# Retention as items among the mixer attention's items: prompts side by side, retention's pieces ahead of the decode items

## The chip, the cores and the metric

The kernel runs on one core of a Trainium2 chip. The time is device time in microseconds of one execution of the whole program, two layers of a network. Lower is better. The five engines of the core are PE (TensorE, matmuls and transposes), DVE (VectorE), ACT (ScalarE), POOL (GpSimd, here it only issues the loads of weights) and SP (SyncE, here it only issues other DMAs). Each runs its own instruction list in order; they wait for one another by semaphores.

## The reference

Each layer is FFN, mixer, cross attention, FFN, each with a layer norm. It is computed for a prompt (256 tokens) and for a batch of 64 sample tokens in decode. The mixer is three heads' groups on the same projections, then one output projection:

```python
o_a, st = retention(aq, ak, av, state, pos, chunk)      # 4 heads
o_b = dilated_prompt(...) / dilated_sample(...)         # windowed softmax attention, 4 heads
o_c = diff_prompt(...) / diff_attend(...)               # differential softmax attention, paged cache
ya = rms_norm(o_a) * silu(g_a)
yc = rms_norm(o_c, subln_g) * (1.0 - lam_init)
x = layer_norm(DEEPNORM_ALPHA * x + concat([ya, o_b, yc]) @ w_out)
```

and retention, for one chunk, is

```python
scores = einsum('bihd,bjhd->bhij', q, k) * decay_mask
inner = einsum('bhij,bjhe->bihe', scores, v)
cross = einsum('bihd,bhde->bihe', q, S) * q_decay
S_new = S * chunk_decay + einsum('bjhd,bjhe->bhde', k * k_decay, v)
out = inner + cross
```

So retention depends on the projections alone, and not on the softmax attention. It has no softmax: its scores are only multiplied by a table. The prompt starts from a state of zero; the samples read a state (S) and write a new one.

## The kernel before, in words

The work of a layer on PE is: FFN 1, the projections, `attention` over the 16 items of MIXER, `retention`, the output projection (`project(1, H_OUT)`), the keys and values of the memory, `attention` over the cross items, and FFN 2.

An item is (kind, number). There are four of each kind. "diff_dec" and "win_dec" are the sample tokens' differential and windowed attention over a cache: wide items, with 1088 and 832 keys per row, whose keys and values come over SP's DMA queue in pairs of transfers. "win_pro" and "diff_pro" are the prompt's: narrow items, with all their operands in SBUF. Each item passes PE (scores), DVE (maxima, with the bias), ACT (exponentials), for prompts DVE again (normalise), PE (transposes of the probabilities), ACT (copies of them to SBUF), PE (values), DVE (outputs).

The table MIXER (L72) sets the order on every engine. PE runs, for item i: scores of i+1, transposes of i, values of i (L923). DVE runs maxima of i+1, outputs of i, normalise of i+1 (L1633); ACT runs copies of i, exponentials of i+1 (L1203). So an item is always one ahead with its scores. The order is diff_dec 0, win_pro 0, win_pro 1, diff_dec 1, win_pro 2, diff_dec 2, win_pro 3, diff_dec 3, then four times diff_pro g, win_dec g. Decode items have their scores in PSUM banks 0 to 2 (L793, L802), the others in banks 3 and 4 (L810, L811). Transposes are L545, the decode items' values L881, those of win_pro L884 and of diff_pro L889.

`retention` (PE L936, DVE L1652, ACT L1232) begins when all items are done: it turns queries and keys (L545, L945, L949), forms four heads' scores (L959) and values (L970 to L972), the samples' scores (L977) and values (L983, L985), the prompt's new state (L991), and the samples' new states (L996, added on DVE at L1688). It also sums the decode items' own outputs (L1003, L1006). Then DVE takes the root mean squares, scales the heads (L1696 and L1710 on), PE transposes y (L545, two banks in turn), ACT and DVE split the result in a high and a low part (L1253, L1723), and the output projection starts (L578).

SP issues the loads of the decode items' keys and values. The buffers go in pairs, and a pair is loaded when the values of the item that had the buffer are done (semaphore o_psum). POOL issues the weights' loads into a ring of slots; the four slots of the output projection are loaded when the values of win_dec 3 are done, since until then the window keys lie there. TensorE's clock is granted at one of two levels, 1.2 and 2.4 GHz; the profile has the mean over a stretch as PEclk, from 0.5 to 1.0.

Of the kernel before, what the change touches and what calls it, by code (L numbers as in the profile page):

```python
# [26 lines left out]
F32 = mybir.dt.float32  # L27
# [6 lines left out]
P = 128  # L34
# [37 lines left out]
MIXER = [("diff_dec", 0), ("win_pro", 0), ("win_pro", 1), ("diff_dec", 1), ("win_pro", 2), ("diff_dec", 2),  # L72
         ("win_pro", 3), ("diff_dec", 3)] + [(k, g) for g in range(4) for k in ("diff_pro", "win_dec")]
CROSS = [(k, g) for g in range(4) for k in ("cross_dec", "cross_pro")]
ITEMS = MIXER + CROSS
NI = len(ITEMS)
BATCHES = [{"diff_dec": 3, "win_dec": 2}.get(k, 1) for k, _ in ITEMS]
BEFORE = [sum(BATCHES[:i]) for i in range(NI)]
NB = sum(BATCHES)
DECODE = [k[-3:] == "dec" for k, _ in ITEMS]  # L80
PROMPTS = [DECODE[:i + 1].count(False) for i in range(NI)]
SCORES_AT = [0 if d else 3 for d in DECODE]


DVE_STEPS = 99

CHUNK_DECAY = [float(np.float32(np.exp(DT * np.log1p(-2.0 ** (-5.0 - h))))) for h in range(HX)]

# [18 lines left out]
def build(nc, a, o):  # L107
    ctx = ExitStack()
    with ctx:
# [64 lines left out]
        pt = sb("pt", [1, DB * NPG], I32)  # L174
        ps = ctx.enter_context(nc.psum_tensor("ps", [P, 8, 512], F32))
# [38 lines left out]
        kd = arena[:, 0:512].rearrange("p (g h d) -> p g h d", g=2, h=HX)  # L214
        qTp = arena[:, 512:1024].rearrange("p (c t) -> p c t", c=2)
        kTp = arena[:, 1024:1536].rearrange("p (c t) -> p c t", c=2)
        qTs = arena[0:64, 1536:1792].rearrange("p (h t) -> p h t", h=HX)
        kTs = arena[0:64, 1792:2048].rearrange("p (h t) -> p h t", h=HX)
        qx = arena[:, 2048:3072].rearrange("p (h g t) -> p h g t", h=HX, g=4)
        aT = [arena[:, 3072:3456], arena[:, 3456:3840]]  # L220
        aTs = arena[0:NS, 3840:4096].rearrange("p (h t) -> p h t", h=HX)
        kx = fm[:, :, :].rearrange("p a b -> p (a b)")[0:NS, 0:2048].rearrange("p (h g d) -> p h g d", h=HX, g=DB)
        sq = fm[:, :, :].rearrange("p a b -> p (a b)")[:, 0:768]
# [74 lines left out]
        e_done = signal("e_done", NI)  # L298
# [3 lines left out]
        o_psum = signal("o_psum", NI)  # L302
        xv_psum = signal("xv_psum", 4)
        xv_done = signal("xv_done", 4)
        o_done = signal("o_done", NI)
        rt_psum = signal("rt_psum", 4)
        rt_act = signal("rt_act", 2)
        rt_dve = signal("rt_dve", 2)
        k_decayed = signal("k_decayed", 1)
        ra_psum = signal("ra_psum", 5)  # L310
        ra_done = signal("ra_done", 5)
# [1662 lines left out]
```

## Time and profile before

| what | value |
|---|---|
| three runs | 1862.1, 1866.9 and 1869.56 us; median 1866.9 |
| profiled execution | 1871.24 us, of it the program's span 1869.6 |
| PE busy | 1743.7 us, 93% of the span |
| DVE, ACT busy | 927.0 us (50%), 667.6 us (36%) |
| chain that ended last, by engine | PE 84%, DVE 6%, DMA 5%, ACT 3% |
| mixer's items, layer 0 | 359.66 to 449.31 us of the span |
| retention and what follows to the output projection, layer 0 | 449.31 to 495.67 us |

The profile has one execution. "Busy" is the time in which an engine executes; on PE, matmuls overlap a little, and a matmul at the low clock counts longer. The larger part of the span are the FFNs and projections, which the change doesn't touch. In a timeline a row is a run of like instructions: its start, how long it took, the line of the kernel, the tiles out<-in with one instruction's shape, and, if the engine was idle ahead of it, for how long, and what released it. A window's row sums the engines' busy times in a stretch.

### The profile page before, as it was taken

The page shows a single profiled execution, that of the slowest core. Times are in us where ns is not written, and L with a number is a line of the kernel's source. Part 1 is how long each engine was busy: PE and PEld are TensorE (multiplying, and loading weights), DVE is VectorE, ACT ScalarE, POOL GpSimd, SP SyncE. Part 2 cuts the span into 40 slices and gives each one's busy share as a digit, 9 for nine tenths or more (in the row PEclk, how much of TensorE's full clock was granted, in tenths as well). Part 3 has the DMA queues.
Part 4 walks back from the last instruction along what each step waited for, and adds up shares of the span by engine and source line. Part 5 has one row for each costly group of instructions (what it writes and reads, how often), then busy time and mean ns, then how long its engine had stood idle before and what let it go on. Part 6 is the DMA issues. An engine that isn't in the chain of part 4 may idle for free.

```text
span 1869.6 us, 29845 instructions
## 1 busy us (share of the span) xinstructions
PE 1743.7 (93%) x12302; PEld 1595.1 (85%) x12302; DVE 927.0 (50%) x1497; ACT 667.6 (36%) x929; POOL 114.8 (6%) x220
## 2 busy tenths in 40 slices
PE   7999999977899799999999999997779988999997
PEld 6999999745789589999999999985468876999997
DVE  5545354534564464553464544554545533645534
ACT  3432233333253243333243332423423432433323
POOL 0000100000000000001100001000000000000010
PEclk9999999988799999999999999998979998999998
DMA  7433464588136633433434434538742564334342
GB/s 244 149 143 131 145 221 151 175 311 318 71 137 202 256 150 135 157 134 133 165 130 139 154 124 150 223 130 299 301 196 102 187 225 192 110 142 157 127 142 75
DMA packets 62898, 319.40 MB, mean 171 GB/s; under 512 B 8922, under 2 KB 11354, under 8 KB 37706
## 3 DMA queue, kind: packets, MB, share of 16 engines
q0 software_dynamic: 31104, 205.53, 31.0%
q1 hardware_dynamic: 31690, 112.36, 16.1%
q8 instruction: 79, 1.29, 0.3%
q14 instruction: 25, 0.20, 0.0%
HBM read 307.08 MB, written 10.79 MB: 170 GB/s over the span
## 4 chain that ended last, share of the span: by engine, by line
PE 84%; DVE 6%; DMA 5%; ACT 3%; issue 1%; SPq 1%; DVEq 0%; ACTq 0%
PE ps L578 21%; PE ps L580 21%; PE ps L579 21%; PE ps L545 4%; PE ps L694 2%; PE ps L696 2%; PE ps L695 2%; DMA ring<-in_wkv 2%; PE ps L881 1%; DMA ring<-in_ckv 1%; DVE bn L1413 1%; PE ps L908 1%; PE ps L692 1%; PE ps L691 1%; DMA cache<-in_ckv 1%
## 5 line engine op out<-in xcount | busy, mean ns | idle before, releaser
L578 PE MATMUL ps<-x_high,w_high 128*128 128x320 f32 x1408 | 437.3, 311 | 1.6 <-DVE w_low L1358 1.6
L579 PE MATMUL ps<-x_low,w_high 128*128 128x320 f32 x1408 | 436.2, 310 | 0.0
L580 PE MATMUL ps<-x_high,w_low 128*128 128x320 f32 x1408 | 436.1, 310 | 0.0
L1069 ACT ACTIVATE w_high<-ring 128x2048 fp32r<-128x2048 f32 (+1 forms) x152 | 256.8, 1691 | 469.9 <-PE ps L580 468.8
L1358 DVE TENSOR_TENSOR w_low<-ring,w_high 128x2048 fp32r<-128x2048 f32 (+1 forms) x152 | 305.7, 2011 | 140.2 <-ACT w_high L1069 140.0
L578 PEld LDWEIGHTS ps<-x_high,w_high 128*128 128x128 f32 x1408 | 265.4, 188 | 3.6 <-DVE w_low L1358 2.6
L579 PEld LDWEIGHTS ps<-x_low,w_high 128*128 128x128 f32 x1408 | 265.3, 188 | 0.0
L580 PEld LDWEIGHTS ps<-x_high,w_low 128*128 128x128 f32 x1408 | 265.3, 188 | 0.0
L514 POOL DMA_DIRECT2D ring<-in_w x216 | 114.6, 531 | 1718.1 <-PE ps L580 1233.7
L578 PE MATMUL ps<-h_high,w_high 128*128 128x320 f32 x704 | 219.9, 312 | 0.0
L580 PE MATMUL ps<-h_high,w_low 128*128 128x320 f32 x704 | 217.5, 309 | 0.0
L579 PE MATMUL ps<-h_low,w_high 128*128 128x320 f32 x704 | 217.4, 309 | 0.0
L1365 DVE TENSOR_TENSOR m_low<-ring,m_high 128x1024 fp32r<-128x1024 f32 x110 | 134.7, 1225 | 150.2 <-ACT m_high L1118 150.2
L1118 ACT ACTIVATE m_high<-ring 128x1024 fp32r<-128x1024 f32 x112 | 118.3, 1060 | 248.9 <-PE ps L580 140.6
L1389 DVE TENSOR_TENSOR gate<-gate,ps 128x320 f32<-128x320 f32 x88 | 43.0, 488 | 252.0 <-PE ps L580 252.0
L579 PEld LDWEIGHTS ps<-h_low,w_high 128*128 128x128 f32 x704 | 132.3, 188 | 0.0
L578 PEld LDWEIGHTS ps<-h_high,w_high 128*128 128x128 f32 x704 | 132.2, 188 | 0.0
L580 PEld LDWEIGHTS ps<-h_high,w_low 128*128 128x128 f32 x704 | 132.1, 188 | 0.0
L578 PE MATMUL ps<-x_high,m_high 128*128 128x320 f32 x384 | 123.2, 321 | 4.5 <-DVE x_low L1726 4.0
L580 PE MATMUL ps<-x_high,m_low 128*128 128x320 f32 x384 | 120.8, 315 | 0.0
L579 PE MATMUL ps<-x_low,m_high 128*128 128x320 f32 x384 | 120.8, 315 | 0.0
L1422 DVE SCALAR_TENSOR_TENSOR xT<-ps,xT 128x320 f32<-128x320 f32 x64 | 31.3, 488 | 109.6 <-PE ps L580 109.6
(287 smaller groups left out, 2440.9 us busy)
## 6 DMA issues: line engine op xcount, KB each, us to landing
ring<-in_w POOLq DMA_DIRECT2D x152, 1024.0 KB, 5.1
ring<-in_w POOLq DMA_DIRECT2D x64, 704.0 KB, 4.2
cache<-in_dkv SPq DMA_DIRECT2D x64, 256.0 KB, 6.1
ring<-in_dkv SPq DMA_DIRECT2D x64, 256.0 KB, 4.2
cache<-in_ckv SPq DMA_DIRECT2D x8, 2048.0 KB, 10.5
ring<-in_ckv SPq DMA_DIRECT2D x8, 2048.0 KB, 7.8
cache<-in_wkv SPq DMA_DIRECT2D x8, 1536.0 KB, 9.0
ring<-in_wkv SPq DMA_DIRECT2D x8, 1536.0 KB, 7.9
```

Source lines behind the costliest of these rows:

```text
L514: pool.dma_start(ring[:, r, 0:n], a[name][bass.ds(l * (a[name].shape[0] // L) + idx, 1)].rearrange("a p c -> (a p) c")).then_inc(w_ready[r ...
L545: return nc.tensor.transpose(out, in_, ident[0:in_.shape[0], 0:in_.shape[0]])
L578: mm(out, wh, xh, start=first, stop=False)
L579: mm(out, wh, xl, start=False, stop=False)
L580: return mm(out, wl, xh, start=False, stop=last)
L694: mm(out, xh, wh[:, c], start=first, stop=False)
L695: mm(out, xh, wl[:, c], start=False, stop=False)
L1069: fn(w_high[:, pos % 2, 0:n], ring[:, pos % RING, 0:n], ACT.Copy).then_inc(hi_w.sem, 1)
L1118: fn(m_high[place][:, q % 2, :], ring[:, pos % RING, 1024 * (q % 2):1024 * (q % 2) + 1024], ACT.Copy)\
L1358: V.tensor_tensor(w_low[:, pos % 2, 0:n], ring[:, pos % RING, 0:n], w_high[:, pos % 2, 0:n].bitcast(F32), ALU.subtract).then_inc(lo_w.sem, 1)
L1365: V.tensor_tensor(m_low[place][:, q % 2, :], ring[:, pos % RING, 1024 * (q % 2):1024 * (q % 2) + 1024], m_high[place][:, q % 2, :].bitcast ...
L1389: V.tensor_tensor(h, h, ps[:, 2 * (j % 2) + 1:2 * (j % 2) + 2, 0:T], ALU.mult).then_inc(prod_done.sem, 1)
```

## The change

Retention becomes 13 further items of MIXER: ret_turn and ret_rows (queries and keys turned), ret_head 0 to 3 (a head's scores and values, prompt), ret_dec (the samples' scores and values), ret_new (the prompt's new state), ret_state 0 to 3 (the samples' new states) and diff_own (the sum of the diff decode items' own outputs). They are the PLAIN items: no exponentials, no transposes, and values for ret_head and ret_dec only. On PE their matmuls stand where scores stand, on DVE they stand where maxima stand (`plain`). The scores go to banks 3 and 4, as those of the prompts. ACT reads the values of ret_head and ret_dec, with the squares (`rows`).

```diff
-MIXER = [("diff_dec", 0), ("win_pro", 0), ("win_pro", 1), ("diff_dec", 1), ("win_pro", 2), ("diff_dec", 2),
...
+MIXER = [("diff_dec", 0), ("win_pro", 0), ("win_pro", 1), ("ret_turn", 0), ("diff_dec", 1), ("win_pro", 2), ("win_pro", 3),
...
 # PE
                 def attention(first, end, before_transposes=None):
...
-                        transposes(i, first)
+                        if SOFT[i]:
+                            transposes(i, first)
...
-                        values(i, first)
+                        if i == 0 or OUTS[i] > OUTS[i - 1]:
+                            values(i, first)
 # PE, scores (some of the kinds)
+                    elif kind == "ret_head":
+                        r = 64 * (n % 2)
+                        q, k = qTp[r:r + 64, n // 2, :], kTp[r:r + 64, n // 2, :]
+                        mm(ps[:, 3, 0:256], k[:, 0:128], q, start=True, stop=True)
+                        last = mm(ps[:, 3, 256:384], k[:, 128:256], q[:, 128:256], start=True, stop=True)
+                    elif kind == "ret_state":
+                        pe.wait_ge(kx_built.sem, kx_built.upto(l, n + 1))
+                        for h in range(HX):
+                            last = mm(ps[:, 3, P * h:P * h + P], view(kx[:, h, 0, 0:1], [[1, P]]),
+                                      tmat(0, NS, 2, 512 + P * h, P), start=True, stop=True)
 # PE, values
+                    if kind in ("ret_head", "ret_dec"):
+                        pe.wait_ge(m_done.sem, m_done.upto(l, i + 1))
+                        pe.wait_ge(o_done.sem, o_done.upto(l, OUTS[i] - 1))
...
 # PE, behind the items
+                def merge():
+                    pe.wait_ge(o_done.sem, o_done.upto(l, OUTS[NM - 1]))
                     for c in range(2):
                         for n in range(4):
-                            last = mm(ps[:, 0, 256 + NS * c:256 + NS * c + NS], own_w[n][:, P * c:P * c + P], token_w[:, n, :],
+                            last = mm(ps[:, 5, NS * c:NS * c + NS], own_w[n][:, P * c:P * c + P], token_w[:, n, :],
...
-                    pe.wait_ge(ya_done.sem, ya_done.upto(l, 1))
-                    for i, c in enumerate((0, 1, 2, 3, 6, 7)):
-                        if i == 4:
+                    for i in range(6):
+                        if i < 4:
+                            pe.wait_ge(ya_done.sem, ya_done.upto(l, i + 1))
+                        elif i == 4:
                             pe.wait_ge(y_done.sem, y_done.upto(l, 1))
-                        if i >= 2:
-                            pe.wait_ge(y_low.sem, y_low.upto(l, i - 1))
 # SP, ahead of cross_pair(0) where they stood behind it
+                sp.wait_ge(m_done.sem, m_done.upto(l, scored("ret_new", 0)))
+                sp.dma_start(layer_of(o["s_pro"], l), view(s_pro, [[1, 512]])).then_inc(out_st.sem, 16)
+                sp.wait_ge(m_done.sem, m_done.upto(l, scored("ret_state", 3)))
+                sp.dma_start(layer_of(o["s_dec"], l), view(s_dec, [[1, 2048]])).then_inc(out_st.sem, 16)
                 cross_pair(0)
 # POOL
                     if pos == POS_MIX + HEAD:
-                        pool.wait_ge(o_psum.sem, o_psum.upto(l, after("win_dec", 3)))
+                        pool.wait_ge(o_psum.sem, o_psum.upto(l, given("ret_dec", 0)))
+                        load(name, pos % RING, pos, index[name], out_slot)
+                        pos, index[name] = pos + 1, index[name] + 1
+                        continue
+                    elif pos == POS_MIX + HEAD + 1:
+                        pool.wait_ge(o_psum.sem, o_psum.upto(l, given("win_dec", 3)))
 # DVE, in place of maxima
+                    if kind == "ret_turn":
+                        V.tensor_copy(view(qTp, [[1, 512]]), ps[:, 3, :])
+                        return V.tensor_scalar(view(kTp, [[1, 512]]), ps[:, 4, :], 0.125, None, ALU.mult)
...
+                    if kind == "ret_state":
+                        if n == 0:
+                            dve.wait_ge(o_psum.sem, o_psum.upto(l, given("ret_dec", 0)))
+                        for h in range(HX):
+                            last = V.scalar_tensor_tensor(s_dec[:, n, h, :], s_dec[:, n, h, :], CHUNK_DECAY[h],
+                                                          ps[:, 3, P * h:P * h + P], ALU.mult, ALU.add)
+                        return last
 # DVE, behind it
+                        elif kind == "ret_state" and n < 3:
+                            spread_keys(n + 1)
 # host
-    nc = _bacc.Bacc("TRN2", target_bir_lowering=False, num_devices=1)
+    nc = _bacc.Bacc("TRN2", target_bir_lowering=False, num_devices=1, dynamic_dma_scratch_size=2048)
```

What was in `retention` on ACT and DVE is spread over the items: the copies of the turned queries and keys go from ACT to DVE, the keys of the states are spread a quarter at a time (`spread_keys`, one 64x512 operation in place of one of 64x2048), and the squares of the prompt's diff heads are taken behind diff_pro 3. `merge` on DVE is what remains behind the last item: a reciprocal, the twelve scalings (now from SBUF, with a signal to PE after each head), the four operations on the diff heads, a copy, and the low parts. Retention's buffers move to a new tensor `spare` and to one that is free at that time, and the first weight slot of the output projection has a place of its own in `spare`, loaded when ret_dec's values are done. The projection waits for the low parts of y one after the other (y_low) in place of all of them. The waits of the items count outputs and exponentials by OUTS and EXPS, since plain items don't have both. The scratch for descriptors of POOL's DMAs is set to 2048 bytes, which makes room for `spare`.

The order of the items is now: diff_dec 0, win_pro 0, win_pro 1, ret_turn, diff_dec 1, win_pro 2, win_pro 3, ret_rows, diff_dec 2, diff_pro 0, diff_pro 1, ret_new, diff_dec 3, diff_pro 2, ret_head 0, diff_own, win_dec 0, ret_head 1 to 3, win_dec 1, ret_dec, diff_pro 3, ret_state 0, win_dec 2, ret_state 1 to 3, win_dec 3.

On PE, before, from the scores of diff_dec 1 to its transposes (L793 its scores, L810 and L811 a prompt's scores, L545 transposes, L884 and L885 the values of win_pro):

```order
L793 MATMUL ps<-ring,qd 32x512 [waits kv_ready3,kv_ready2,m_done]
L793 MATMUL ps<-ring,qd 32x512 x7
L793 MATMUL ps<-fm,qd 32x64 x4
L545 MATMUL ps<-ident,arena 128x128 [waits t_done,p_done]
L545 MATMUL ps<-ident,arena 128x128 x2
L884 MATMUL ps<-arena,hid 64x256 [waits o_done,t_done]
L885 MATMUL ps<-arena,hid 64x128
L810 MATMUL ps<-fm 128x128 [waits m_done]
L811 MATMUL ps<-fm 128x256
L545 MATMUL ps<-ident,arena 128x128 [waits t_done,e_done]
```

The transposes and values of win_pro 1 stand between diff_dec 1's scores and its transposes, with the scores of win_pro 2 behind them. In the changed program PE has, at the same place (L818 the scores of diff_dec 1, L871 and L872 a prompt's scores, L566 transposes, the first two rows of them being ret_turn, L964 and L965 the values of win_pro):

```order
L566 MATMUL ps<-ident,hid 128x128 [waits m_done]
L566 MATMUL ps<-ident,hid 128x128 x7
L566 MATMUL ps<-ident,arena 128x128 [waits t_done,p_done]
L566 MATMUL ps<-ident,arena 128x128 x2
L964 MATMUL ps<-arena,hid 64x256 [waits o_done,t_done]
L965 MATMUL ps<-arena,hid 64x128
L818 MATMUL ps<-ring,qd 32x512 [waits kv_ready3,kv_ready2,m_done]
L818 MATMUL ps<-ring,qd 32x512 x7
L818 MATMUL ps<-fm,qd 32x64 x4
L871 MATMUL ps<-fm 128x128 [waits m_done]
L872 MATMUL ps<-fm 128x256
L566 MATMUL ps<-ident,arena 128x128 [waits t_done,e_done]
```

What moved: the transposes and values of win_pro 1 are now ahead of diff_dec 1's scores, with ret_turn ahead of them, and between the scores and the transposes of diff_dec 1 only the scores of win_pro 2 are left. It is so at the other decode items too, with a prompt's or a retention item's scores there.

On DVE, before, behind the last item (L1600 is the output of win_dec 3, all below it is retention):

```order
L1600 SCALAR_TENSOR_TENSOR gate<-ps,weights,heads_w 128x256 [waits o_psum,dve_step]
L1656 TENSOR_TENSOR arena<-hid,kdec 128x256 [waits out_prj]
L1656 TENSOR_TENSOR arena<-hid,kdec 128x256
L1658 TENSOR_TENSOR fm<-hid,kmask 64x2048
L1661 COPY arena<-ps 64x256 [waits rt_psum]
L1662 TENSOR_TENSOR arena<-ps,qdec 128x1024
L1665 TENSOR_SCALAR arena<-ps 64x256 [waits rt_psum]
L1668 TENSOR_TENSOR arena<-ps,decay 128x256 [waits ra_psum]
```

Some 60 more operations follow until the projection. In the changed program, at the same place (L1666 is the same output, L1740 the scalings, of which there are twelve):

```order
L1666 SCALAR_TENSOR_TENSOR gate<-ps,weights,heads_w 128x256 [waits o_psum,dve_step]
L1735 RECIPROCAL small<-small 128x24 [waits rsd_done]
L1740 SCALAR_TENSOR_TENSOR tok<-tok,small,hid 128x128 [waits dve_step]
L1740 SCALAR_TENSOR_TENSOR tok<-tok,small,hid 128x128
L1740 SCALAR_TENSOR_TENSOR tok<-tok,small,hid 64x128
```

What moved: between the last output and the scalings a reciprocal is left, the rest of retention's operations stand among the items.

## Rows read from the trace of the kernel before

**Rows 1.** Busy times by window: us, each engine's busy (count), PEclk, DMA share, GB/s.
```profile
359.66:449.31 89.65, 64.50 (x880) 40.26 (x880) 39.03 (x164) 34.69 (x97) 0.00 (x0) 0.90 0.87 329
449.31:495.67 46.36, 35.97 (x211) 28.14 (x211) 24.84 (x68) 11.71 (x39) 2.12 (x4) 0.71 0.37 149
1272.69:1407.01 134.32, 100.26 (x1090) 68.99 (x1090) 63.84 (x231) 46.57 (x136) 2.12 (x4) 0.84 0.71 271
359.66:377.10 17.44, 13.42 (x136) 7.55 (x140) 7.73 (x29) 5.99 (x15) 0.00 (x0) 0.80 0.95 341
```

**Rows 2.** Timeline of PE, first turns: start, us, line, op, count, [idle before <-releaser].
```profile
359.66 1.92 PE L793 MATMUL ps<-cache,qd 128*32 128x512 f32 x16 [0.49 <-issue]
...
364.96 1.07 PE L545 MATMUL ps<-ident,arena 128*128 128x128 f32 x8 [2.41 <-ACT arena L1179]
...
366.93 3.52 PE L881 MATMUL ps<-cache,arena 128*32 128x128 f32 x64 [0.36 <-ACT arena L1191]
...
370.73 0.48 PE L810 MATMUL ps<-fm 64*128 64x128 f32 x2
...
374.31 3.24 PE L793 MATMUL ps<-ring,qd 128*32 128x512 f32 x16
```

**Rows 3.** Timeline of PE, diff_dec 2 beside win_pro 2, and the next scores.
```profile
386.09 1.92 PE L793 MATMUL ps<-cache,qd 128*32 128x512 f32 x16 [0.94 <-DMA cache<-in_dkv]
...
391.28 1.09 PE L545 MATMUL ps<-ident,arena 128*128 128x128 f32 x8 [0.39 <-ACT arena L1179]
...
393.29 1.95 PE L881 MATMUL ps<-cache,arena 128*32 128x128 f32 x64 [0.36 <-ACT arena L1191]
395.17 0.42 PE L881 MATMUL ps<-hid,arena 64*32 64x128 f32 x8
400.46 3.64 PE L793 MATMUL ps<-ring,qd 128*32 128x512 f32 x16 [4.87 <-DMA ring<-in_dkv]
```

**Rows 4.** Timeline of PE, the pairs of diff_pro and win_dec.
```profile
411.36 0.42 PE L881 MATMUL ps<-hid,arena 64*32 64x128 f32 x8
...
415.72 0.39 PE L891 MATMUL ps<-hid,arena 128*128 128x64 f32 x2
...
430.65 1.50 PE L802 MATMUL ps<-cache,qw 128*32 128x512 f32 x16 [0.80 <-DMA cache<-in_wkv]
...
435.00 0.98 PE L545 MATMUL ps<-ident,arena 128*128 128x128 f32 x7
...
438.21 0.42 PE L881 MATMUL ps<-hid,arena 64*32 64x128 f32 x8
...
441.25 0.32 PE L802 MATMUL ps<-fm,qw 128*32 128x64 f32 x8
...
444.26 0.98 PE L545 MATMUL ps<-ident,arena 128*128 128x128 f32 x7 [0.74 <-ACT arena L1179]
```

**Rows 5.** Timeline of PE in the tail, retention.
```profile
462.37 0.64 PE L970 MATMUL ps<-hid,arena 128*128 128x128 f32 x2
...
472.83 0.43 PE L983 MATMUL ps<-hid,arena 64*64 64x128 f32 x2
...
474.12 1.91 PE L991 MATMUL ps<-hid,arena 128*64 128x128 f32 x16
...
479.72 1.51 PE L1003 MATMUL ps<-hid,token_d 128*64 128x256 f32 x6
```

**Rows 6.** Timeline of DVE in the tail.
```profile
450.38 2.28 DVE L1658 TENSOR_TENSOR fm<-hid,kmask 64x2048 f32<-64x2048 f32 x1
...
477.23 3.48 DVE L1688 SCALAR_TENSOR_TENSOR s_dec<-s_dec,ps 128x128 f32<-128x128 f32 x16
...
480.96 3.18 DVE L1696 SCALAR_TENSOR_TENSOR tok<-ps,small,hid 128x128 f32<-128x128 f32 x12
...
485.68 0.68 DVE L1710 TENSOR_TENSOR tok<-tok,small 128x512 f32<-128x512 f32 x1
...
487.99 1.21 DVE L1365 TENSOR_TENSOR m_low<-ring,m_high 128x1024 fp32r<-128x1024 f32 x1
```

More of the change, by code:

```diff
@@ L356, in entry, with given, scored, slot @@
             return place[:, base + at:base + at + w]
-        def after(kind, g):
+        def given(kind, g):
+            return OUTS[ITEMS.index((kind, g))]
+        def scored(kind, g):
             return ITEMS.index((kind, g)) + 1
+        def slot(pos):
+            return out_slot if pos == POS_MIX + H_OUT // 2 else ring[:, pos % RING, :]
         def half_done(eng, l, q):
@@ L458, in cross_pair @@
                         if g == 0 and b2 == 0:
-                            sp.wait_ge(o_psum.sem, o_psum.upto(l, after("win_dec", 2)))
+                            sp.wait_ge(o_psum.sem, o_psum.upto(l, given("win_dec", 2)))
                         elif g == 1:
@@ L1201, in copies, with rows @@
                         last.then_inc(t_done.sem, 1)
+                def rows(i):
+                    kind, n = ITEMS[i]
+                    act.wait_ge(o_psum.sem, o_psum.upto(l, OUTS[i]))
+                    if kind == "ret_head":
+                        for g in range(2):
+                            fn(scrap[g], ps[:, 7, P * g:P * g + P], ACT.Square, accum_out=small[:, 12 + 4 * g + n:13 + 4 * g + n])
+                        last = fn(ytok[:, 0:2, P * n:P * n + P], ps[:, 7, 0:2 * P].rearrange("p (g e) -> p g e", g=2), ACT.Copy)
+                    else:
+                        for h in range(HX):
+                            fn(lp[0:NS, P * h:P * h + P], ps[0:NS, 7, P * h:P * h + P], ACT.Square, accum_out=small[0:NS, 20 + h:21 + h])
+                        last = fn(ytok[0:NS, 2, 0:512], ps[0:NS, 7, :], ACT.Copy)
+                    last.then_inc(o_done.sem, 1)
                 def attention(first, end):
@@ L1205, in attention @@
                     for i in range(first, end):
-                        copies(i)
-                        if i + 1 < end:
+                        if SOFT[i]:
+                            copies(i)
+                        if i + 1 < end and SOFT[i + 1]:
                             exponentials(i + 1)
+                        if ITEMS[i][0] in ("ret_head", "ret_dec"):
+                            rows(i)
                         if i + 2 == NI:
@@ L1547, in maxima @@
                         V.tensor_reduce(st[0:r1, 4:5], st[0:r1, 0:2], AX.X, ALU.max, negate=True).then_inc(m_done.sem, 1)
+                    elif kind in PLAIN:
+                        plain(kind, n).then_inc(m_done.sem, 1)
+                        if kind == "ret_turn":
+                            for g in range(2):
+                                last = V.tensor_tensor(kd[:, g, :, :], view(tmat(0, P, g, 256, 1), [[64, HX], [1, 64]]),
+                                                       view(kdec[:, g, 0:1], [[1, HX], [0, 64]]), ALU.mult)
+                            last.then_inc(k_decayed.sem, 1)
+                        elif kind == "ret_rows":
+                            spread_keys(0)
+                        elif kind == "ret_state" and n < 3:
+                            spread_keys(n + 1)
                     elif kind in ("win_pro", "diff_pro"):
```

368 lines of the change are left out of this document (165 added, 203 removed).

## The prediction

> **What bounds the kernel now.** I first split the mixer of each layer into two stretches, the stream of the 16 attention items and the tail behind it, by the busy times of the engines in given windows [rows 1]. In layer 0 the stream runs from 359.66 to 449.31, 89.65 us, and the tail (retention, heads, the transposes of y) from there to the first matmul of the output projection at 495.67, 46.36 us. Together that is 136.0 us; layer 1 takes 134.3 for the same. So the change touches 270.3 us of a span of 1869.6. In the stream PE shows 64.5 us busy, with TensorE's granted clock at 0.90; in the tail 36.0 us at 0.71. DVE is at 39.0 us of 89.65 and ACT at 34.7: neither bounds the stream. What does is the round trip of each item: scores on PE, maxima on DVE, exponentials on ACT, transposes on PE.
>
> The timeline of PE shows two kinds of turn. The first diff_dec has only a prompt's scores to run under its round trip: scores at 359.66, transposes at 364.96 after 2.41 us idle [rows 2]. From diff_dec 2 on a prompt's transposes and values also stand there: scores at 386.09, the prompt's work, transposes at 391.28 after 0.39 us, values until 395.17 + 0.42 = 395.59 [rows 3]. That pair of items took 9.5 us. The reader should keep one thing from this: **a prompt item beside a decode item costs nothing, because it lies in a wait.** The same holds behind: diff_pro and win_dec go as a pair from 430.65 to 438.21 + 0.42 = 438.63, 8.0 us [rows 4].
>
> **Part 1, the tail.** All 46.4 us of retention leave it except the scaling and the transposes of y. Behind the last decode item there remain, as one chain on DVE: twelve scalings 3.18; the four operations on the diff heads, two of 0.7 and two of about half that, 2.2; half a weight slot's low part 1.21 [rows 6]; and some small ones (the last item's output, a reciprocal, a copy, the first low part of y), which I put at 1.6 together as an estimate. Sum **8.2 us**. The y transposes now go to six banks and no longer wait for the two that were reused, so PE stays off this chain. The gain is 46.4 - 8.2 = 38.2 us per layer. One cover can fail: weight slots 1 to 3 of the output projection are still loaded only behind win_dec 3, and the project comes 38 us sooner. I take it at nothing, because slot 0 (a buffer of its own, loaded sooner) must be used up first; should they be late by a us or so, that is 2 us in both layers.
>
> **Part 2, the stream without the clock.** The new order puts the prompts in pairs beside one another and a retention item (which has no transposes) ahead of nearly every decode item. On PE the scores of a decode item are then followed by the scores of one more item, and at once by its own transposes. So each decode item has the bare round trip of the first one, and each prompt its own turn.
> - diff_dec: scores to transposes 364.96 - 359.66 = 5.3 [rows 2]; transposes to the end of the values 395.59 - 391.28 = 4.3 [rows 3]; 9.6 each. That is as long as the pair in before.
> - win_dec: 1.6 scores, a wait from 441.57 to 444.26 = 2.7 if nothing is taken out of it, and 3.6 (the same remaining work as from transposes to 438.63) = 7.9 each [rows 4]. Also as long as the pair.
> - Four and four: 38.4 + 31.6 = **70.0**.
> - Prompts on their own: win_pro took 374.31 - 370.73 = 3.6 behind a decode item [rows 2], of which I put 0.5 down to the clock: 3.1. diff_pro 0 took from 411.36 + 0.42 = 411.78 to 415.72 + 0.39 = 416.1 [rows 4]: 4.3. Four of each: 29.6, of which I take **29**, since the last one has a decode item's scores ahead of it. Their scores lie in another item's wait, their transposes and values don't.
> - Retention: those that lie in the prompts' or decodes' waits cost nothing (ret_turn, ret_rows, ret_new, and the scores of ret_head 1, ret_dec and ret_state 1). Not hidden: diff_own, six of whose eight matmuls took 1.51, 2.0 [rows 5], and the values of head 0, 0.7; five more pieces of the heads at about 0.65 (at half clock the values of one head run from 462.37 in pieces of 0.64; halved) 3.3; ret_dec's values, four heads of 474.12 - 472.83 = 1.3, 5.2, and about 1.3 for the wait on its mask and scores [rows 5]; ret_state 2 and 3, each behind DVE's quarter of 3.48 and of 2.28, 1.44 [rows 6], 3.0. Sum **15.5**.
> - The waits for pages and windows (4.87 us at 400.46 the longest [rows 3]) go: the items are further apart than before, and the loads are released by the same items. If they stay, 4.9 per layer comes back.
>
> Together 70.0 + 29 + 15.5 = **114.5 us at full clock**. Two added costs I take at nothing: the copies that move from ACT to DVE (DVE is under half busy), and the two state stores, now ahead of the cross-attention loads on SP's queue. Each store waits for a retention item there, and what is queued behind it is a load that is needed only after the projection. Without that slack it is a few us once.
>
> **Part 3, the clock.** This is the term that decides, and it can't be read directly. In the stretch without the prompts' cover, 359.66 to 377.10, the granted clock was 0.80 [rows 1]: with two levels, 1.2 and 2.4 GHz, 40% of the time at 1.2. There diff_dec's values took 3.52 us against 1.95 later, and the next scores 3.24 against 1.92 [rows 2, 3]: 2.9 us lost in 7.0 us of low clock, 0.41 per us. Over all of the old stream 0.90 means 17.9 us low, and the losses that I can point to (these and 3.64 against 1.92 at 400.46) are 4.6, 0.26 per us. I take 0.33. Which clock will the new stream have? It is made of turns like that first stretch, and of retention's work, whose tail had 0.71. I take **0.80**, the nearest row: length X = 114.5 + 0.4 x 0.33 x X, so X = 114.5 / 0.868 = **131.9 us**. With 0.90 (20% low) it is 114.5 / 0.934 = 122.6, with 0.71 (58% low) 114.5 / 0.809 = 141.5.
>
> The sum: layer 0, 131.9 + 8.2 - 136.0 = +4.1; layer 1, +5.8. Together +9.9 us on a profiled execution of 1871.2. That one stands 4 us above the median of 1866.9, so on the median **1877 us**.
>
> By its row the clock also fell where PE hardly waited: the scores at 374.31, 3.24 us, show no idle time ahead of them, and those of the same kind behind a wait of 0.94 at 386.09 took 1.92 [rows 2, 3]. The Trainium skill, TensorE: Matmul & The Clock Gate (HAM oscillation), puts such falls down to idle gaps of PE between bursts of matmuls, with DMA waits as its example. The scores behind the DMA wait of 4.87 us agree with it (3.64 us), the scores at 374.31 don't. By that rule alone the new stream, without DMA waits, would keep its clock: that is rival A.
>
> **The rivals.**
> - A, the clock holds (the other side). Gaps in the new stream are of 2.4 us and less, and without the waits for DMA nothing longer is left. At full clock a layer's stream is 114.5 and the total 2 x (114.5 + 8.2) - 270.3 = -25 us, 1842; at the old stream's 0.90, 2 x (122.6 + 8.2) - 270.3 = -9, 1858. It decides from a stream under 127 us, which is where 8.2 + X equals the old mean of 135.2. For it: PE does retention's matmuls in waits in which it idled. Against it: the stretch of 0.80.
> - B, the clock falls as in the old tail, 0.71, since prompts and retention are chains of short matmuls between the engines: 2 x (141.5 + 8.2) - 270.3 = +29, 1896. For it: the tail's own clock. Against it: decode items still fill half of the stream.
> - C, the key waits stay, because SP's loads are released by items that come later: 2 x 4.9 on top of the forecast, 1887. Against it: two items' time lies between release and use.
>
> **How the numbers follow.** A measurement here tells about 0.5% (9.3 us) from nothing, so "same" is 1857.6 to 1876.2. The forecast (a clock between 0.76 and 0.86) has 0.55, and it straddles that bound: 0.33 same, 0.22 slower. A has 0.22 (0.20 faster, 0.02 same), B 0.15, C 0.08, both slower. Faster 0.20, same 0.35, slower 0.45. The range leaves out full clock below and the last of B above: 1850 to 1896. With cases of both signs in it, the forecast's own range is 1865 to 1885 (those two clocks give 2 x 126.2 + 16.4 - 270.3 = -2 and 2 x 136.0 + 16.4 - 270.3 = +18).
>
> **What would show it.** Right: the tail shrinks to 8 us; the stream grows to about 132 us; ahead of each decode item's transposes PE waits some 2 us for ACT; the waits for DMA in the stream are gone; the granted clock of the stream is near 0.80. Wrong: a stream under 127 us. If its clock is 0.9 or more, Part 3 failed; if the clock is 0.8 and the stream is still short, the turns of Part 2 overlap more than I hold, and the prompts' 29 us are the first to look at. A tail well over 8 us would point to the weight slots.

## The result, and the profile after

The changed kernel takes 1893.53 us (median of four runs, 1886.56 to 1901.29) against 1867.49 for the kernel before: 1.0145 of its time, with an interval of 1.010 to 1.019. It is slower, by 26 us of the medians. The profiled execution took 1894.63 us, of it the span 1893.0, 23.4 us more than the span before.

The first view of after is the one of [rows 1], busy times by window: the stream of layer 0 and the tail behind it, then layer 1 (us, busy time of each engine and count, PEclk, DMA share, GB/s).

```profile
360.40:497.52 137.12, 104.84 (x1056) 71.14 (x1056) 55.24 (x208) 41.22 (x128) 0.53 (x1) 0.79 0.60 224
497.52:505.62 8.10, 5.61 (x34) 3.88 (x35) 7.84 (x22) 4.19 (x8) 1.59 (x3) 0.92 0.99 411
1284.99:1423.27 138.28, 104.64 (x1056) 70.86 (x1056) 55.40 (x208) 41.48 (x128) 0.53 (x1) 0.79 0.59 219
1423.27:1431.38 8.11, 5.98 (x34) 4.08 (x35) 7.85 (x22) 3.98 (x7) 1.59 (x3) 0.89 0.98 414
```

The tail went from 46.4 to 8.1 us. The stream went from 89.7 to 137.1 us in layer 0. Mixer as a whole: 145.2 against 136.0 us, and 146.4 against 134.3, so 9.2 + 12.1 = 21.3 of the 23.4 us are lost here. The clock of the stream is 0.79, where it was 0.90.

The timeline of PE in layer 0 has the turns, as [rows 2] to [rows 4] had them. L818 are the scores of diff_dec 1 and 2, L566 transposes, L961 values, L859 the product of keys for ret_state 3; the last row with 2.69 us is win_dec 3.

```profile
377.95 1.92 PE L818 MATMUL ps<-ring,qd 128*32 128x512 f32 x16
...
383.15 1.09 PE L566 MATMUL ps<-ident,arena 128*128 128x128 f32 x8 [2.32 <-ACT arena L1193]
...
385.15 3.54 PE L961 MATMUL ps<-ring,arena 128*32 128x128 f32 x64 [0.36 <-ACT arena L1205]
...
397.36 3.64 PE L818 MATMUL ps<-cache,qd 128*32 128x512 f32 x16
...
404.38 1.09 PE L566 MATMUL ps<-ident,arena 128*128 128x128 f32 x8 [1.86 <-ACT arena L1193]
...
412.30 0.89 PE L566 MATMUL ps<-ident,arena 128*128 128x128 f32 x3 [1.46 <-DVE arena L1654]
...
484.11 2.05 PE L859 MATMUL ps<-hid,spare 64*128 64x128 f32 x8 [1.77 <-DVE spare L1550]
...
491.77 1.75 PE L566 MATMUL ps<-ident,arena 128*128 128x128 f32 x7 [2.69 <-ACT arena L1193]
```

Each decode item waits 1.2 to 2.7 us for ACT's exponentials, where before only the first one had 2.41 and the others at most 0.74 [rows 2 to 4]. None of PE's waits in the stream is for DMA any more. The values at 385.15 and the scores at 397.36 are at the low clock: 3.54 and 3.64 us in place of 1.95 and 1.92 [rows 3]. Summed by what PE waited for, from the start of the items to the projection (us, times, longest):

```profile
PE ps L566 <- ACT arena L1193: 16.5, 8, 2.7
PE ps L566 <- DVE arena L1654: 3.0, 2, 1.5
PE ps L961 <- ACT arena L1211: 2.9, 4, 0.8
```

The tail on DVE, which answers to [rows 6]: the scalings, the first operation of the diff heads, the half slot's low part.

```profile
498.40 3.23 DVE L1740 SCALAR_TENSOR_TENSOR tok<-tok,small,hid 128x128 f32<-128x128 f32 x12
501.56 0.68 DVE L1744 TENSOR_TENSOR tok<-tok,small 128x512 f32<-128x512 f32 x1
...
503.87 1.21 DVE L1382 TENSOR_TENSOR m_low<-spare,m_high 128x1024 fp32r<-128x1024 f32 x1
```

### The profile page after: what moved, and what is told of

It reads as the page before. It is cut to its first block, busy times and chain, and to the rows that moved or that the text cites. A ratio compares the mean times of both kernels' runs of the same rounds, so it can differ in the third digit from the quotient of the medians.

```text
span 1893.0 us, 29867 instructions
## 1 busy us (share of the span) xinstructions
PE 1765.2 (93%) x12302; PEld 1608.3 (85%) x12302; DVE 930.9 (49%) x1507; ACT 668.0 (35%) x931; POOL 115.0 (6%) x220
## 4 chain that ended last, share of the span: by engine, by line
PE 86%; DVE 6%; ACT 4%; DMA 2%; issue 1%; SPq 0%; DVEq 0%; ACTq 0%
PE ps L599 21%; PE ps L601 21%; PE ps L600 21%; PE ps L566 5%; PE ps L961 3%; PE ps L717 2%; PE ps L718 2%; PE ps L719 2%; DMA ring<-in_ckv 1%; ACT arena L1193 1%; DVE arena L1596 1%; DVE bn L1430 1%; PE ps L818 1%; PE ps L988 1%; PE ps L715 1%
## 5 line engine op out<-in xcount | busy, mean ns | idle before, releaser
L1382 DVE TENSOR_TENSOR m_low<-ring,m_high 128x1024 fp32r<-128x1024 f32 x106 | 129.9, 1225 | 150.4 <-ACT m_high L1132 150.4
L530 POOL DMA_DIRECT2D ring<-in_w x214 | 113.7, 532 | 1465.7 <-PE ps L601 1073.1
L1132 ACT ACTIVATE m_high<-ring 128x1024 fp32r<-128x1024 f32 x108 | 114.4, 1061 | 242.3 <-PE ps L601 137.6
L566 PE MATMUL ps<-ident,arena 128*128 128x128 f32 (+1 forms) x224 | 42.8, 327 | 46.3 <-ACT arena L1193 33.4
```

The source lines that it names most:

```text
L530: pool.dma_start(ring[:, r, 0:n] if dst is None else dst, a[name][bass.ds(l * (a[name].shape[0] // L) + idx, 1)].rearrange("a p c -> (a p) c")
L566: return nc.tensor.transpose(out, in_, ident[0:in_.shape[0], 0:in_.shape[0]])
L1132: fn(m_high[place][:, q % 2, :], slot(pos)[:, 1024 * (q % 2):1024 * (q % 2) + 1024], ACT.Copy)\
L1382: V.tensor_tensor(m_low[place][:, q % 2, :], slot(pos)[:, 1024 * (q % 2):1024 * (q % 2) + 1024], m_high[place][:, q % 2, :].bitcast(F32), ...
```

## The experiments

Three theories stood to be told apart. **Cover**: the loss is that prompt and decode items no longer lie in one another's waits. **Insertion**: retention's own pieces among the items are what costs, wherever the prompts stand. **Clock**: the waits cost little by themselves, and most of the loss is the low clock that comes with them.

### One part at a time: the order of the prompts, with retention behind

In both runs all 13 items of retention stand behind win_dec 3, and the diff heads' squares are taken behind ret_dec. The 16 attention items have the old order in the first and the changed one in the second.

```diff
 # old_order_behind
+MIXER = [("diff_dec", 0), ("win_pro", 0), ("win_pro", 1), ("diff_dec", 1), ("win_pro", 2), ("diff_dec", 2),
+         ("win_pro", 3), ("diff_dec", 3), ("diff_pro", 0), ("win_dec", 0), ("diff_pro", 1), ("win_dec", 1),
+         ("diff_pro", 2), ("win_dec", 2), ("diff_pro", 3), ("win_dec", 3), ("ret_turn", 0), ("ret_rows", 0),
...
 # new_order_behind
+MIXER = [("diff_dec", 0), ("win_pro", 0), ("win_pro", 1), ("diff_dec", 1), ("win_pro", 2), ("win_pro", 3),
+         ("diff_dec", 2), ("diff_pro", 0), ("diff_pro", 1), ("diff_dec", 3), ("diff_pro", 2), ("win_dec", 0),
+         ("win_dec", 1), ("diff_pro", 3), ("win_dec", 2), ("win_dec", 3), ("ret_turn", 0), ("ret_rows", 0),
...
```

Expected of the old order:

> The changed kernel with the 16 attention items in the order of the kernel before, and all 13 items of retention behind win_dec 3, one after another; the new tail stays. Cover theory (the loss is that prompts and decode items no longer cover one another): the attention items take again 88 to 90 us up to the values of win_dec 3, the 13 items about 37 at a clock like the old tail's, the tail 8 to 10, so about 135 us of mixer per layer, as in the kernel before: 1860 to 1875 us. Insertion rival (retention's pieces among the attention items are what costs): the same 88 to 90 us for the attention items; it is the next run that tells the two apart.

Expected of the new order:

> The changed kernel with the 16 attention items in the changed order among themselves (prompts in pairs), and all 13 items of retention behind win_dec 3. Only the place of the prompts differs from the run with the old order. Cover theory: the attention items take 98 us at full clock and 105 to 112 with the low clock's share, 17 to 23 more than in the old order; the whole is 35 to 45 us slower than that run: 1900 to 1915 us. Insertion rival: without retention between them the attention items take 88 to 92 us in this order too, and the whole is within 8 us of the run with the old order.

Measured: 1883.69 us (ratio 1.0099, 1.0066 to 1.0133) and 1911.94 us (1.0264, 1.0224 to 1.0304). The windows of old_order_behind, from the first scores to the end of win_dec 3, and from there to the projection, layer 0:

```profile
357.43:447.16 89.73, 67.90 (x890) 44.17 (x892) 40.88 (x167) 34.97 (x97) 0.00 (x0) 0.87 0.78 286
447.16:503.83 56.67, 45.59 (x202) 34.50 (x202) 22.47 (x64) 10.24 (x38) 2.11 (x4) 0.60 0.32 126
```

and of new_order_behind:

```profile
360.07:459.63 99.56, 68.52 (x890) 42.56 (x892) 40.66 (x167) 34.56 (x97) 0.00 (x0) 0.85 0.69 258
459.63:512.91 53.28, 42.20 (x204) 32.81 (x203) 22.47 (x64) 10.19 (x38) 2.11 (x4) 0.66 0.34 131
```

The attention items take 99.6 us in the new order and 89.7 in the old one. In layer 1 it is 101.3 and 91.1. So the prompts' move costs 10 us a layer without any retention between the items. Insertion as the only cause falls. Cover has the direction, though half of the size that I expected (17 to 23); the whole is 28 us slower than with the old order, where I had expected 35 to 45. A miss of mine is the second row of the old order: retention as items, one behind the other, with tail, takes 56.7 us where the old function took 46.4 [rows 1]. I had expected about 46, and 1860 to 1875 us for the whole. Two things differ that may account for it, and no run tells them apart: the items' scores share banks 3 and 4, one item ahead, where the old function used all eight banks; and the clock there was 0.60 against 0.71. So before anything is hidden, the item form first adds 10 to the 46 us that leave the tail.

### Filling the waits

In the changed kernel, two matmuls whose results nobody reads stand ahead of the transposes of each decode item, in its wait.

```diff
+                    if kind in FILL:
+                        if BEFORE[i] >= BEFORE[first] + 2:
+                            pe.wait_ge(t_done.sem, t_done.upto(l, BEFORE[i] - 1))
+                        for _ in range(FILL[kind]):
+                            mm(ps[:, 5 + BEFORE[i] % 2, :], ident[:], tmat(0, P, 0, 512, 512), start=True, stop=True)
                     if DECODE[i]:
                         pe.wait_ge(e_done.sem, e_done.upto(l, EXPS[i]))
```

> The changed kernel with two more matmuls (128x512, identity by projections, into the bank that the transposes overwrite next, result unused) ahead of the transposes of each mixer decode item, where PE waits 1.2 to 2.7 us for the exponentials. Two such matmuls should take 1.9 us at full clock and 3.6 at the low one. Clock theory (of the 22 us per layer above 115, most are low clock, and the low clock comes from these waits): the granted clock of the stream rises from 0.79 to 0.92 or more, the stream shrinks from 137 to 120 to 126 us, the whole to 1862 to 1875 us. Rival (the waits themselves are the loss, the clock follows from the short matmuls of prompts and retention): the clock stays below 0.85 and the added matmuls lengthen the stream, by up to 1 us per decode item: 1893 to 1910 us.

Measured: 1854.72 us, median of ten runs (1849.57 to 1874.05; ratio to before 0.9949, 0.9915 to 0.9983), 39 us less than without the matmuls. Its profile happens to be the slowest of the ten runs, 1874.05 us, and shows both cases: the stream of layer 0 and of layer 1.

```profile
358.14:480.58 122.44, 103.85 (x1088) 65.79 (x1088) 55.30 (x208) 41.22 (x128) 0.53 (x1) 0.93 0.65 242
...
1270.56:1403.09 132.53, 115.60 (x1088) 71.69 (x1088) 55.43 (x208) 41.11 (x128) 0.53 (x1) 0.83 0.60 225
```

The same instructions take 122.4 us at 0.93 and 132.5 at 0.83. Added work made the kernel faster, and the faster layer is the one with the higher clock. The clock theory stands, with two misses: the median lies below the 1862 to 1875 us expected, and in layer 1 of this slowest run the clock rose to 0.83 only, so filling the decode items' waits alone doesn't always hold it. No run put the same matmuls at another place, so it isn't shown that they must stand in the waits.

To have the length with the clock held throughout, a further run fills the waits of the prompts and of ret_state 3 too. FILL counts the matmuls ahead of an item's transposes, FILL_V names the kinds with one of 128x256 ahead of their values, and FILL_S is the width of the one ahead of ret_state 3's product.

```diff
+FILL = {("diff_dec", 0): 2, ("diff_dec", 1): 2, ("diff_dec", 2): 2, ("diff_dec", 3): 2, ("win_dec", 0): 2, ("win_dec", 1): 2, ("win_dec", 2): 2, ("win_dec", 3): 2, ("diff_pro", 0): 1, ("diff_pro", 2): 1}
+FILL_V = ("win_pro", "diff_pro", "win_dec")
+FILL_S = {("ret_state", 3): 512}
```

> The changed kernel with unused matmuls in all of the larger waits of its stream: two of 128x512 ahead of the transposes of every decode item, one ahead of those of diff_pro 0 and 2 and of the keys' product of ret_state 3, and one of 128x256 ahead of the values of every prompt item and win_dec. It is meant to measure the stream's length with the clock held, which the prediction put at 114.5 us. If that term was right and the clock is the rest: granted clock 0.96 or more, stream 113 to 118 us, 1838 to 1850 us in all. Rival (the turns themselves are longer than 114.5 by the missing 5 us per layer): with the clock at 0.96 or more the stream is 119 to 123 us, 1851 to 1860 us.

Measured: 1847.28 us (ratio 0.9893, 0.9864 to 0.9922). Stream and tail of layer 0, stream of layer 1:

```profile
356.99:473.35 116.36, 104.99 (x1118) 65.25 (x1118) 55.24 (x208) 41.22 (x128) 0.53 (x1) 1.00 0.68 251
473.35:481.46 8.11, 5.36 (x36) 3.84 (x35) 7.85 (x22) 4.44 (x9) 1.58 (x3) 1.00 1.01 429
1258.94:1375.29 116.35, 104.99 (x1118) 65.26 (x1118) 55.39 (x208) 41.24 (x128) 0.53 (x1) 1.00 0.68 251
```

A clock of 1.00, and 116.36 and 116.35 us: both layers agree to 0.01 us as soon as the clock is out of the way. What I had put at 114.5 is 116.4 (the unused matmuls included). The rival's 119 to 123 us is out. The tail of layer 1 is 8.1 as well.

### The same in the kernel before

Is the filled wait a property of the changed order? Two runs put unused matmuls in waits of the kernel before: first two of 128x512 ahead of diff_dec 0's transposes and ahead of retention's first values, and fourteen of 128x128 ahead of the third transposes of y; then also one of 128x256 ahead of the values of each prompt and win_dec (the expectation has it as two of 128x128).

```diff
+                    if i == 0:
+                        for _ in range(2):
+                            mm(ps[:, 5, :], ident[:], tmat(0, P, 0, 512, 512), start=True, stop=True)
                     if DECODE[i]:
...
+                        if h == 0:
+                            for _ in range(2):
+                                mm(ps[:, 6, :], ident[:], tmat(0, P, 0, 512, 512), start=True, stop=True)
                         pe.wait_ge(ra_done.sem, ra_done.upto(l, h + 1))
...
+                        if i == 2:
+                            for _ in range(14):
+                                mm(ps[:, 1, 0:P], ident[:], ident[:], start=True, stop=True)
```

> The kernel before, with unused matmuls in three of its waits per layer: two of 128x512 ahead of the transposes of diff_dec 0 and ahead of the first values of retention, fourteen of 128x128 ahead of the third transposes of y. If filled waits hold the clock in any order, the low-clock time of the old tail (20 and 17 us of 46) falls to under 10 us, and the whole by 8 to 14 us: 1853 to 1860 us. If the gain of the filled waits belongs to the changed order alone, within 4 us of the kernel before.

> The kernel before with the unused matmuls of before_fill and, in its stream, two more of 128x128 ahead of the values of every prompt item and of win_dec. It is meant to measure the kernel before with the clock held throughout, for comparison with the changed kernel with the clock held (124.5 us of mixer per layer in its profile). If the order of the change costs nothing but clock: granted clock of the stream 0.98 or more, mixer 121 to 124 us per layer, 1836 to 1844 us. Rival (the kernel before still has several us of low clock in its 84 us of stream): mixer under 119 us, 1826 to 1834 us, and the change would be a loss of 5 us per layer at any clock.

Measured: 1842.64 us (ratio 0.9846, 0.9799 to 0.9892) and 1842.3 us (0.9874, 0.9847 to 0.9901). Stream and tail of layer 0 and of layer 1, of before_fill and then of before_hold:

```profile
358.46:443.32 84.86, 63.10 (x884) 39.60 (x884) 38.98 (x163) 34.69 (x97) 0.00 (x0) 0.96 0.93 348
443.32:481.45 38.13, 32.48 (x243) 25.72 (x243) 24.83 (x68) 11.71 (x39) 2.11 (x4) 0.99 0.46 178
1257.89:1341.88 83.99, 62.23 (x884) 38.58 (x884) 39.11 (x163) 34.70 (x97) 0.00 (x0) 0.96 0.91 341
1341.88:1380.01 38.13, 32.49 (x244) 25.73 (x243) 24.83 (x68) 11.71 (x39) 2.11 (x4) 0.98 0.51 202
```
```profile
358.37:442.15 83.78, 66.97 (x908) 41.99 (x908) 39.15 (x163) 34.67 (x97) 0.00 (x0) 0.98 0.90 345
442.15:480.77 38.62, 33.90 (x244) 27.32 (x243) 24.83 (x68) 11.69 (x39) 2.11 (x4) 0.96 0.49 194
1258.10:1343.92 85.82, 67.66 (x908) 42.22 (x908) 39.16 (x163) 34.67 (x97) 0.00 (x0) 0.96 0.89 337
1343.92:1382.63 38.71, 33.06 (x244) 25.90 (x243) 24.84 (x68) 11.69 (x39) 2.11 (x4) 0.95 0.50 192
```

A few unused matmuls in a kernel that I took as tuned give 24 to 26 us, about twice of what I had expected of before_fill. The expectation had the old tail's low-clock time too small (20 and 17 us): at 0.71 it is 58% of 46.4, 27 us in either layer. The old tail takes 38.1 us with its clock at 0.99, in place of 46.4 at 0.71. The second run adds matmuls and gains nothing. So the mixer of the kernel before is 123.0 and 122.1 us in before_fill and 122.4 and 124.5 in before_hold, and that of the changed kernel 116.4 + 8.1 = 124.5 us in both layers. **With the clock nearly held the change gains nothing: it lies between no loss and a loss of 2.4 us a layer.** The comparison favours the changed kernel a little. Its clock was 1.00, where the kernel before had 0.95 to 0.99 in these stretches; at the price of a low clock found below (0.36 us per us) I estimate that before_fill has some 3 us more to gain in layer 0.

### Orders that give the cover back

The first of these orders came with decode items side by side or a prompt directly ahead of them, and retention's items in groups.

```diff
 # beside
+MIXER = [("diff_dec", 0), ("diff_dec", 1), ("win_pro", 0), ("win_pro", 1), ("ret_turn", 0), ("ret_new", 0),
+         ("ret_head", 0), ("ret_head", 1), ("win_pro", 2), ("diff_dec", 2), ("diff_pro", 0), ("diff_dec", 3),
...
 # beside2
+MIXER = [("diff_dec", 0), ("diff_pro", 0), ("diff_dec", 1), ("ret_turn", 0), ("ret_head", 0), ("ret_new", 0),
+         ("win_pro", 0), ("diff_dec", 2), ("diff_pro", 1), ("diff_pro", 2), ("diff_dec", 3), ("ret_rows", 0),
+         ("ret_head", 1), ("win_pro", 1), ("win_dec", 0), ("diff_own", 0), ("ret_head", 2), ("ret_head", 3),
+         ("ret_dec", 0), ("diff_pro", 3), ("win_dec", 1), ("ret_state", 0), ("ret_state", 1), ("win_dec", 2),
+         ("win_pro", 2), ("ret_state", 2), ("ret_state", 3), ("win_pro", 3), ("win_dec", 3)]
```

> The changed kernel with another order of the same 29 items: most decode items stand next to another decode item or have a prompt directly ahead of them, so that a prompt's transposes and values lie under a decode item's round trip again, and retention's items stand in groups. Cover theory: full-clock length about 104 us, with the low clock's share 107 to 112; mixer 116 to 121 us with the tail, against 135 in the kernel before: 1827 to 1842 us. Insertion rival: the stream stays at 125 us or more, as retention's 13 pieces are all in it: 1870 us or more.

Measured: 1865.7 us (ratio 0.9993, 0.9975 to 1.0011), no better than before, and far above what I expected. The timeline of PE, layer 1, the scores of diff_dec 1:

```profile
1281.06 3.48 PE L818 MATMUL ps<-ring,qd 128*32 128x512 f32 x16 [6.88 <-DMA ring<-in_dkv]
```

The keys of diff_dec 1 aren't there when diff_dec 0's scores are done. Neither theory had that. The next order puts a prompt between them, and has one directly ahead of six of the eight decode items (not seven, as the expectation counts): diff_dec 0 stands first, and win_dec 2 stands behind a retention item.

> The changed kernel with a third order of the same items. The order of the run called beside had diff_dec 0 and 1 next to one another, and its trace shows that PE then waits 6.9 to 7.7 us for the keys of diff_dec 1. Here a prompt item stands between them, seven of the eight decode items have a prompt directly ahead of them, and retention's items stand in groups ahead of those prompts. Cover theory with the key wait as the reason that beside fell short: the wait of 7 us becomes under 1, the clock of the stream is 0.90 or more, stream 107 to 114 us, mixer 116 to 123: 1840 to 1852 us. Rival (beside fell short because retention's items lower the clock wherever they stand): stream 118 to 126 us, 1858 to 1870 us.

Measured: 1851.28 us (ratio 0.9907, 0.9864 to 0.9950), at the upper end of the cover theory's range. The wait for the keys of diff_dec 1 is gone, as that theory had it. Its clock did not come: the stream is 120.0 us at 0.83 in layer 0 and 113.7 at 0.89 in layer 1, where 107 to 114 at 0.90 or more was expected and the rival had 118 to 126. So the total alone doesn't decide between the two here. With matmuls in the larger waits that are left, and then in nearly all of them:

> The order of beside2, with unused matmuls (128x512) in the waits that are left: two ahead of the transposes of diff_dec 0 and win_dec 2, one ahead of those of diff_pro 1, diff_pro 2 and win_pro 3. Clock theory: the granted clock of the stream rises by 0.02 to 0.06 over beside2, stream 106 to 110 us: 1836 to 1846 us, and less scatter between runs. Rival (with the covered order the clock is no longer the bound): within 3 us of beside2.

> The order of beside2 with unused matmuls in nearly all of its waits: those of beside2_fill, and one of 128x256 ahead of the values of every prompt item and win_dec, and ahead of the scores of ret_new, win_pro 1, ret_head 3 and (128x512) win_pro 3. Clock theory: the granted clock of the stream 0.94 to 1.0 (beside2_fill: 0.88 in layer 0), stream 110 to 115 us, of which 3 us is the wait for the keys of diff_dec 2: 1826 to 1838 us, below the kernel before with filled waits (1842.6). Rival (what is left is round trips and keys, not clock): 1838 to 1844 us.

Measured: 1840.01 us (0.9822, 0.9773 to 0.9870) and **1832.42 us (0.9808, 0.9784 to 0.9832)**. The total of beside2_fill is as expected, its stream (117.9 us, 113.4 in layer 1) is longer than the 106 to 110 expected. Streams of layer 0, beside2, beside2_fill and beside2_hold, each from its own profile:

```profile
357.47:477.50 120.03, 98.09 (x1056) 65.89 (x1056) 55.49 (x208) 41.56 (x128) 0.53 (x1) 0.83 0.67 255
```
```profile
358.64:476.56 117.92, 99.02 (x1070) 64.41 (x1070) 55.47 (x208) 41.49 (x128) 0.53 (x1) 0.88 0.69 261
```
```profile
357.11:466.65 109.54, 98.53 (x1102) 63.00 (x1102) 55.50 (x208) 41.48 (x128) 0.53 (x1) 0.97 0.73 278
```

The same order takes 120.0, 117.9 and 109.5 us at 0.83, 0.88 and 0.97. At 0.97 its mixer is 109.5 + 8.1 = 117.6 us in layer 0 and 0.3 more in layer 1, some 5 below the kernel before with its waits filled and 7 below the changed one. That is what the order is worth, 14 of the 61 us between the changed kernel and this one in two layers; most of the rest is clock (43 us of mixer between the changed kernel and after_hold). The longest single wait of PE that is left in it is for the keys of diff_dec 2:

```profile
PE ps L825 <- DMA cache<-in_dkv: 2.4, 1, 2.4
```

### The scratch for descriptors

The one part of the change outside the mixer, in the kernel before:

```diff
+    nc = _bacc.Bacc("TRN2", target_bir_lowering=False, num_devices=1, dynamic_dma_scratch_size=2048)
```

> The kernel before with the descriptor scratch of POOL's DMAs at 2048 bytes, the part of the change that stands outside the mixer. Main theory: no difference, 1863 to 1872 us, and the loads of weights land in the same 5.1 us. Rival (the smaller scratch holds the loads back): slower by 3 us or more, with longer idle times of PE ahead of the FFNs' matmuls.

Measured: 1861.94 us (ratio 0.9968, 0.9937 to 0.9998). It isn't slower, so the rival is out. The 7 us less are not shown to come from the scratch. Between the two profiled runs it is 7.6 us, and 6.0 of them stand behind the mixer of layer 1, in a stretch that the scratch run has at a higher clock; the kernel before, then the run:

```profile
1407.01:1869.60 462.59, 437.35 (x2928) 409.27 (x2928) 223.66 (x300) 164.39 (x208) 28.63 (x54) 0.96 0.41 146
```
```profile
1405.45:1862.00 456.55, 431.05 (x2928) 404.27 (x2928) 223.54 (x300) 164.31 (x208) 28.54 (x54) 0.98 0.42 148
```

before_fill and before_hold, with the old scratch, take 455.8 and 455.4 us there at 0.98. So totals move by some 7 us outside the mixer too, and orders are better compared by the mixer's windows than by totals.

## Why the prediction was right in direction and short in size

The forecast was 1877 us, slower by 10, and the time is 1893.5, slower by 26. It lies at the upper end of the range, where rival B stood, but not by B's mechanism. Point by point:

- **The tail**: 8.2 said, 8.1 measured. The three loads of weights behind win_dec 3 did no harm: in the 40 us from the projection's start in layer 0 PE waits for weights nowhere, and 1.0 us in all.
- **The bare round trips**: said to be some 2 us ahead of each decode item's transposes. Measured 16.5 us for eight. Right, and so is the vanishing of all waits for DMA.
- **The stream at full clock**: 114.5 said, 116.4 measured in after_hold. Of the 1.9 us I can name one place: ret_state 2 and 3 take 4.0 us there (461.43 to the next scores at 465.42), where I had 3.0, since ret_state 3 waits for DVE to spread its keys (1.77 us at 484.11 in the changed kernel). Some may be the unused matmuls' own.
- **The clock of the stream**: 0.80 said, from the first 17 us of the old stream, and 0.79 measured. This was the term I thought the least certain, and that it came out so near is in part luck. The prediction reads the stretch in layer 0 alone. Layer 1 of the same trace has the same items in it at 0.90, and with 0.90 the sum gave 1858 us and a faster kernel. In the changed kernel the first 17 us have 0.90 in layer 0 and 0.73 in layer 1. Here they are, layer 1 before, then both layers after:

```profile
1272.69:1290.20 17.51, 12.95 (x151) 7.76 (x151) 9.09 (x34) 6.55 (x16) 0.00 (x0) 0.90 0.95 334
```
```profile
360.40:377.95 17.55, 12.79 (x136) 8.35 (x136) 9.65 (x33) 6.49 (x16) 0.00 (x0) 0.90 0.96 345
1284.99:1302.50 17.51, 13.53 (x130) 9.57 (x131) 7.72 (x29) 6.09 (x15) 0.00 (x0) 0.73 0.94 323
```

  What was right is the direction: with a bare wait at every decode item the stream's clock falls.
- **What a low clock costs** was put too low. I took 0.33 us per us of low clock, between 0.26 and 0.41. A clock of 0.79 over 137.12 us is 57.6 us low, and 137.1 - 116.4 = 20.7 us are lost: 0.36; in layer 1 (138.3 - 116.35) / 58.1 = 0.38, between what I took and the upper end. Put into the formula one after the other, the measured length, price and clock add 2.2, 1.9 and 1.1 us in layer 0 and 2.1, 3.0 and 1.2 in layer 1. These are the 5.2 and 6.4 us that the stream misses, and no one term makes up most of it.
- **Outside the mixer** I took nothing. The spans differ by another 2.1 us there, which is less than the 7 us by which that part moves between runs. The medians differ by 26, where the profiled spans differ by 23.4; the four runs lie 15 us apart, and the longest had the lowest mean clock, 0.90 against 0.95 to 0.96.
- **Rival A** (the clock holds) stood on there being no long wait for DMA any more. There was none, and the clock fell to 0.79. The Trainium skill, TensorE: Matmul & The Clock Gate (Part 1: The HAM clock gate), has the clock follow how busy PE has lately been; after_hold agrees with that (1.00 once most of the waits of 0.6 to 2.7 us are filled). The same page of the Trainium skill, under HAM oscillation, takes waits for DMA as its example; in this stream the clock fell with no wait for DMA at all, and no wait of PE was longer than 2.7 us.
- **What it bought**: layer 0 went from 136.0 to 145.2 us. With the clock nearly held it is 123.0 against 124.5. So 1.5 of the 9.2 us are work and waits and 7.7 are clock; with the 3 us that before_fill may still have to gain (the estimate above) it would be some 4 and 5. I had the change as a loss of cover that costs some clock. It is for the larger part a loss of clock: what the cover was worth by itself is nearly made up by the shorter tail.

## What to carry to other kernels

Before work is moved off the path in a kernel of short matmuls, look at the granted clock by stage, and hold it first with matmuls that nobody reads in the waits: here that alone gave 1.3 to 1.5%, where the best order without it gave 0.9%. Price an order of items twice, once at full clock and once with the clock of the nearest stretch of the same pattern. Read that stretch in every layer: the same 17 us had 0.80 and 0.90 in one trace, and the two give forecasts of opposite sign. Two kinds of items that cover one another should not be parted lightly to make room for a third: here that cost 10 us a layer.

## What was not expected of the hardware

- Added matmuls shorten a kernel. In the kernel before, the low-clock share of the tail went from 58% (0.71) to 2% (0.99), and the tail from 46.4 to 38.1 us, by sixteen unused matmuls.
- Two layers of the same program differ by 10 us in one execution (122.4 us at 0.93 and 132.5 at 0.83 in fill_waits), and agree to 0.01 us when the clock is held (116.36 and 116.35). The ten runs of fill_waits scatter by 25 us, and their mean clock goes with it: 0.985 in the shortest, 0.968 in the longest. Where runs of one kernel scatter so, the clock is the place to look.
